# Convolution taps and the next head's preparation moved to other steps of a hybrid DeltaNet block

## What was changed

The keys' taps stand at levels 1a, 1c and 2a instead of 2a, 2c and 3a. The values' taps stand at 3c, 4a, 4c and 5a, one each, instead of two at 4a and two at 5a. The queries' taps stand at 4a and 4c instead of 4c and 5a. The keys' SiLU goes from 3a to 2a. Sums of squares, decays, window decays and key products go half a level sooner; VectorE's part of the key products is done behind the chain step of level 5a, ahead of that level's tap. In the third pass the projection products are dealt otherwise, with the same total of 88.

```diff
-PREP_AT = {"level3c": "sumsq_k", "level4a": "decay", "level4c": "decay_win", "level5a": "kk", "level6a": "sumsq_q"}
+PREP_AT = {"level3a": "sumsq_k", "level3c": "decay", "level4a": "decay_win", "level4c": "kk", "level6a": "sumsq_q"}
 ...
 FILL = (
     (10, 10, 10, 10, 10, 8, 10, 8, 8, 6, 4, 4, 6),
     (10, 10, 10, 10, 10, 8, 10, 8, 8, 6, 4, 4, 6),
-    (10, 10, 10, 8, 8, 4, 8, 6, 8, 6, 2, 4, 4),
+    (10, 10, 10, 10, 10, 6, 8, 6, 6, 4, 2, 3, 3),
     (6, 6, 6, 6, 4, 4, 0, 0, 0, 0, 0, 0, 0),
 )
 ...
-TAPS = {"level2a": "kk", "level2c": "k", "level3a": "k", "level4a": "vv", "level4c": "qq", "level5a": "vvqq"}
-SILU_K_AT, SILU_QV_AT = "level3a", "level5a"
+TAPS = {"level1a": "kk", "level1c": "k", "level2a": "k", "level3c": "v", "level4a": "vqq", "level4c": "vqq", "level5a": "v"}
+SILU_K_AT, SILU_QV_AT = "level2a", "level5a"
+COUPLING_AT = CHAIN_STEPS[11]
 ...
                     elif step in CHAIN_STEPS:
                         if h:
                             chain(h - 1, step)
-                        if h + 1 < HEADS:
-                            conv_taps(dve, h + 1, due, taken)
-                        due = ""
-                    elif step in PREP and h + 1 < HEADS:
+                        if step == COUPLING_AT and h + 1 < HEADS:
+                            prep(h + 1, "kk")
+                        if step != "chain0":
+                            if h + 1 < HEADS:
+                                conv_taps(dve, h + 1, due, taken)
+                            due = ""
+                    elif step in PREP and step != "kk" and h + 1 < HEADS:
                         prep(h + 1, step)
```

## The program it belongs to

```python
qkv = jax.nn.silu(causal_dwconv(qkv_raw, conv_w))      # four taps
k = l2norm(heads(k))
gamma = jnp.exp(jnp.where(incl, diff, -jnp.inf))       # decays
kk = jnp.einsum('bhnid,bhnjd->bhnij', k, k)            # key products
a_mat = jnp.where(strict, kk * beta[..., :, None] * gamma, 0.0) + jnp.eye(CHUNK)
sol = lax.linalg.triangular_solve(a_mat, rhs, lower=True, unit_diagonal=True)
...
def step(S, inp):                                      # the chain over the chunks
    v_new = u_c - jnp.einsum('bhck,bhkv->bhcv', w_c, S)
    ...
    S = S * gl_c[..., None, None] + jnp.einsum('bhck,bhcv->bhkv', kd_c, v_new)
```

## Where the time went without the edit

| | before |
|---|---|
| time, median of 3 runs | 425.27 us (422.95 to 426.78) |
| the profiled execution's own time | 426.0 us |
| span of its slowest core, core 0 | 424.3 us |
| spans of the 8 cores | 415.2 to 424.3 us |
| TensorE matmul busy | 379.4 us (89%) |
| VectorE busy | 240.5 us (57%) |
| ScalarE busy | 173.9 us (41%) |
| GpSimd busy | 149.2 us (35%) |
| 70 to 270 us: TensorE, VectorE busy | 179.25 us, 124.46 us |

### Profiler output for the unedited kernel

One profiled execution on the slowest core, in us unless ns is written; L12 is line 12 of the kernel. 1 busy time (PEld: TensorE's weight loads), 2 busy tenths in 40 slices (PEclk: granted clock), 3 DMA queues, 4 the chain that ended last, 5 costly groups with the idle time before them and its releaser, 6 DMA issues.

```text
span 424.3 us, 7393 instructions; the slowest of 8 cores (415.2 to 424.3 us)
## 1 busy us (share of the span) xinstructions
PE 379.4 (89%) x2922; PEld 324.1 (76%) x2922; DVE 240.5 (57%) x509; ACT 173.9 (41%) x301; POOL 149.2 (35%) x157
## 2 busy tenths in 40 slices
PE   0799997989699998998978798989999999999994
PEld 0557865867577676876878687989999999999993
DVE  5997997575856669466864546424433333323333
ACT  2873365155440545306433043215443444344444
POOL 9323356731709026420310420002444333444340
PEclk9999999899999999899979989999888888888988
DMA  7931100005500021000499802500897777878001
GB/s 201 312 127 52 50 2 21 30 0 163 235 2 2 2 99 51 2 2 0 141 305 323 322 3 67 185 0 2 297 287 267 253 271 273 282 283 294 26 0 50
DMA packets 13170, 56.02 MB, mean 132 GB/s; under 512 B 1744, under 2 KB 3024, under 8 KB 10064
## 3 DMA queue, kind: packets, MB, share of 16 engines
q1 hardware_dynamic: 12848, 55.40, 37.9%
q10 hardware_dynamic: 288, 0.16, 0.3%
HBM read 55.03 MB, written 0.52 MB: 131 GB/s over the span
## 4 chain that ended last, share of the span: by engine, by line
PE 65%; DVE 13%; issue 7%; DMA 7%; ACT 5%; POOL 2%; SPq 0%; DVEq 0%; ACTq 0%; POOLq 0%
PE ps L1751 22%; PE ps L1451 14%; DMA stage<-in_w_in 4%; PE ps L1567 3%; PE ps L1729 3%; DMA big<-in_xT 3%; PE ps L1731 3%; PE ps L1733 3%; DVE rstd_row L965 2%; DVE kv L398 2%; PE ps L1525 2%; PE ps L1377 2%; PE ps L1409 2%; PE ps L1537 1%; PE ps L1468 1%
## 5 line engine op out<-in xcount | busy, mean ns | idle before, releaser
L1751 PEld LDWEIGHTS ps<-kv,ring 128*128 128x128 f32 x704 | 95.3, 216 | 1.7
L1751 PE MATMUL ps<-kv,ring 128*128 128x130 f32 x704 | 95.4, 302 | 0.0
L624 POOL TENSOR_TENSOR slab_lo<-ring,slab_hi 128x1024 fp32r<-128x1024 f32 x22 | 51.9, 2358 | 107.0 <-ACT slab_hi L871 107.0
L1290 DVE SCALAR_TENSOR_TENSOR raw<-ps,cols,raw 128x128 f32<-128x128 f32 x88 | 30.9, 351 | 71.2 <-ACT raw L881 69.7
L1451 PE MATMUL ps<-xw_hi,slab_hi 128*128 128x512 f32 (+1 forms) x120 | 49.3, 411 | 0.0
L1451 PE MATMUL ps<-xw_hi,slab_lo 128*128 128x512 f32 (+1 forms) x120 | 48.0, 400 | 0.0
L1451 PE MATMUL ps<-xw_lo,slab_hi 128*128 128x512 f32 (+1 forms) x120 | 47.7, 398 | 0.0
L881 ACT ACTIVATE raw<-ps,cols 128x128 f32<-128x128 f32 x44 | 20.1, 457 | 52.1 <-PE ps L1751 52.1
L513 POOL TENSOR_TENSOR slab_lo<-stage,slab_hi 128x256 fp32r<-128x256 f32 x24 | 18.4, 797 | 57.9 <-ACT slab_hi L640 57.9
L785 ACT ACTIVATE t<-ps 128x256 f32<-128x256 f32 x24 | 9.2, 384 | 59.4 <-PE ps L1377 59.1
L1451 PE MATMUL ps<-xwn,stage 128*128 128x146 f32 x176 | 28.2, 310 | 5.3 <-DMA stage<-in_w_in 5.3
(11 more groups left out here) (307 smaller groups left out, 707.7 us busy)
## 6 DMA issues: line engine op xcount, KB each, us to landing
ring<-in_w_up SPq DMA_DIRECT2D x22, 1024.0 KB, 7.2
ring<-in_w_down SPq DMA_DIRECT2D x22, 512.0 KB, 8.1
stage<-in_w_in SPq DMA_DIRECT2D x20, 512.0 KB, 5.6
big<-in_xT SPq DMA_DIRECT2D x8, 512.0 KB, 12.7
big<-in_w_out SPq DMA_DIRECT2D x1, 2560.0 KB, 13.1
big<-in_w_out SPq DMA_DIRECT2D x1, 1024.0 KB, 5.3
xwn<-in_xT SPq DMA_DIRECT2D x1, 520.0 KB, 3.7
big<-in_w_out SPq DMA_DIRECT2D x1, 512.0 KB, 3.9
```

What stands on the lines that cost most here:

```text
L624: pool_.tensor_tensor(down_lo[:, g % 2, :], ring_down(g), down_hi[:, g % 2, :].bitcast(F32), ALU.subtract)\
L1290: dve.scalar_tensor_tensor(y, bank(up_bank(g, e))[:, LEAD - tap:WIN - tap], cols[:, c + LEAD - tap:c + LEAD - tap + 1], y, ALU.mult, ALU.add)\
L1751: last = pe.matmul(bank(up_bank(g, e))[:, 0:WIN], ring_up(g)[:, e, k, :], h2[:, k, :], start=(k == 0), stop=(k == KT - 1))
```

## On the chip

The kernel now needs 2.9% less time.

The kernel after took 412.52 us (412.23 to 412.75, 4 runs) and the kernel before 424.81 us (422.95 to 426.78, 4 runs). The ratio is 0.971, with a 95% interval of 0.9664 to 0.9755.

A forecast was written before the change was run, and what follows sets the result against it. TensorE was taken to set the pace while the inverses are built, mostly waiting for VectorE or ScalarE where it stops. Gains 5.0 + 2.3 + 0.8, less 1.5 and 1.0, gave 5.6 us: 419.5 us predicted, range 413.5 to 424.5 us.

The forecast's parts named there:

- Level five: VectorE's level-five update of the inverse (L1216): both TensorE waits for it, 5.0 us together, should go.
- the sum of 4.5 us that leaves the stretch: VectorE before the level-five update: 3.12 - 1.56 of value taps, 1.57 of query taps, 1.33 us idle for decays leave.
- Clock: TensorE's granted clock: a little comes back, 0.5 to 1 us, entered in the sum as 0.8 us.
- Keys' sums: TensorE's three waits for the keys' sum of squares, 2.8 us: most goes as keys' taps end sooner, say 2.3 us.
- New waits at levels four a and four c: Each of these levels takes a value and two query taps; 1.5 us of new waits allowed as loss.
- The last passes' slabs: Last pass's 5.3 us of waits for weight slabs: not shortened by moving products forward; 1 us of growth allowed.

## Looking back

### Why the prediction came out too small

**What happened.** The direction was right and the size was not: 5.8 us were forecast, 12.3 us measured. The main cause of the gain is the update of the inverse at level five in the first two passes, for which TensorE had waited 5.1 us in the mean of the cores and now waits 0.8 us. From step 5c to the end of the pass the first lost 4.2 and the second 2.0 us, 6.2 of the 9.6 us by which the mean core got shorter; for this part the prediction had 5.0 us and 0.8 us of clock.

**The step that failed** is the rest of the sum. The prediction took off 1.0 us for longer waits for weight slabs and 1.5 us for new waits at levels four a and four c; the third and fourth pass got 2.0 us shorter instead (1.1 us in a second execution of the kernel after, on another chip), and at those two levels no such wait came. And it had no term for the slowest core, which sets the time and had stood further above the mean before than after.

**Why it took two moves.** The coupling matrix of the next head stands ahead of the level-five update on VectorE, and needed both the convolution taps before it and GpSimd's decays. Before, on core 0, the first pass had the taps done at 110.5 us and the decays at 111.8 us, and the second both within 0.2 us of each other (164.5 and 164.3 us). With the value and query taps dealt out alone, TensorE's wait stayed at 4.0 us and VectorE stood idle 3.4 us for the decays. With the preparation and the keys' taps moved alone it stayed at 4.8 us. Sizes are compared here by the mean span of cores of like clock, those whose mean granted clock was above 0.96 in an execution. Against the kernel that has only the third pass's products dealt anew, the taps brought 1.5 us, the preparation 3.5 us, and both with the coupling ahead 8.0 us: 3.0 us (error 0.6) are the pair's alone. The kernels stood on two chips, on which the kernel before had 405.5 and 405.2 us. In the first two passes by themselves the three numbers are 1.5, 2.3 and 7.6 us.

**Level five, forecast as 5.0 us: right in mechanism, with one part unseen.** The prediction named taps and decays both, and the sum of 4.5 us that leaves the stretch. It did not see why the decays come sooner by so much. They moved not by half a level only: on GpSimd they changed places with the split of a weight slab, and begin at 97.9 instead of 107.9 us. With that exchange alone undone, cores of like clock took 4.7 us more and the coupling began at 108.6 instead of 105.9 us on core 0. That the decays came soon enough was luck, as far as the prediction goes.

**Clock, forecast as 0.5 to 1 us: 1.7 us behind this wait, 1.0 to 1.7 us over all four passes.** Windows of core 0 before, level five of the first pass (TensorE's busy time is the first after the length, the granted clock the third number from the end):

```profile
110.00:114.50 4.50, 1.70 (x14) 1.05 (x6) 3.13 (x6) 2.86 (x4) 3.06 (x5) 1.00 0.52 210
114.50:118.50 4.00, 3.59 (x31) 2.53 (x34) 3.18 (x6) 1.16 (x3) 0.54 (x1) 0.57 0.02 4
```

and after:

```profile
105.00:109.00 4.00, 4.00 (x45) 3.04 (x46) 3.97 (x6) 2.29 (x4) 2.26 (x3) 1.00 0.86 297
109.00:113.00 4.00, 3.22 (x43) 2.04 (x42) 3.77 (x8) 3.50 (x6) 1.11 (x1) 1.00 0.23 89
```

Before, TensorE was idle for most of 4.5 us and then had a granted clock of 0.57 over 4 us; 8 of 8 cores show such a fall there before, and none after. A fall costs 4.0 x (1 - 0.57) = 1.7 us of a busy TensorE, paid right behind the wait of 3.2 us, so that this wait costs half as much again as its own length. Steps 6a and 6c of the first pass, which hold no such wait, shrank by 1.25 and 0.3 us. Over the four passes together a core was granted half speed for 12.8 us before and for 9.4 us after (10.7 us when the kernel after was run again on another chip), the third pass having more of it than before; half of the difference is 1.7 (1.0) us. The Trainium skill, in "TensorE: Matmul & The Clock Gate", section "HAM oscillation — how this bites in real kernels", describes a loop in which each wait for data is followed by a stretch at the lower clock; the trace agrees, with the lower clock of 0.5 behind this wait on every core. Behind the shorter wait of the second pass, 1.8 us, the clock fell on 1 of 8 cores.

**Keys' sums, forecast as 2.3 us: about right.** All 2.8 us of that wait are gone, 1.7 us in the first two passes and 1.1 us in the third. The stretch from step 2a to step 5c of the first two passes got shorter by 0.7 and 0.9 us, new waits in it counted.

**New waits at levels four a and four c, allowed as 1.5 us: none came there, and 1.4 us came elsewhere.** They were a guess with no row behind it. On core 0 the taps of 1.75 and 1.57 us behind the update of 4c ran while TensorE did key products and projection products, and in the first two passes TensorE has no wait of more than 0.3 us for VectorE at these levels. But a keys' tap of level 1c now stands on VectorE ahead of an evacuation (L1194) for which TensorE waits at level 2a: 0.8 and 0.6 us in the first two passes in the mean of the cores (1.2 and 0.6 us in the second execution). Before, its waits at the same kind of product had been 0.4 us in the two passes together. So the size of the allowance was near by luck, and its place and its taps were not the ones named.

**The last passes' slabs, allowed as 1.0 us lost: the sign was wrong.** TensorE's waits for slabs did not grow: 4.7 us in the mean of the cores before, 4.5 us after, 4.4 us in a second execution. The prediction put them all in the last pass; 2.2 of the 4.7 us stood in the third. The new deal of products alone took 2.3 us off cores of like clock, and 1.8 us off passes three and four together, with slab waits of 3.4 us. With the full change these two passes lost 2.0 us (1.1 us in the second execution), and of that up to 1.1 us is the third pass's wait for the keys' sum. So the prediction was out by 1 to 3 us here, and how much of it the deal brings in the full change is open. It had reasoned from the wait for slabs as a fixed end, without looking at when the loads are issued.

**The slowest core, not in the sum.** The mean core got 9.6 us shorter, the time 12.3 us. Before, the slowest core stood 5.9 us above the mean of the eight (424.3 against 418.4 us), after 1.9 us (410.7 against 408.8). Of the 5.9 us, 3.3 stood in the four passes (188.3 against 185.0 us), where this core was granted half speed for 20.5 us and the mean core for 12.8 us, and 2.1 in the MLP, which the change does not touch (124.9 against 122.8 us from the first product of the split up-projection to the end). On another chip the same pair gave 10.9 us, and single cores of like clock 10.3 us. So some 2 us of the 12.3 are most likely how the clock fell on the cores in the kernel before, and not its structure; why it fell so is open.

### What to carry to other kernels

Where an instruction waits for two producers that end nearly together (here 1.3 us apart in one pass and 0.2 us in the next), moving one of them buys little more than the gap between them; look up both ends in every pass before pricing a move, and move both. Look also at what the moved work now stands in front of: the keys' taps brought 1.4 us of new waits at the level they moved to. In kernels whose engines all follow one list of steps, read what a moved step passes on every engine: here the exchange on GpSimd, which no line of the diff shows, was worth 4.7 us. Count a wait of TensorE that is long enough to lose the clock with its slow stretch, and compare kernels on single cores of like clock where the slowest of eight decides the time.

### What was not expected of the hardware

The same four decays took 2.81 us on GpSimd while VectorE stood idle (in the first pass of two of the runs: with the value and query taps dealt out alone, and with the decays put back behind the split) and 2.9 to 4.8 us beside VectorE's work; 4.80 us in the second pass before, where VectorE was busy for 4.73 us of them. A key or value tap took 1.27 to 1.29 us where GpSimd was idle, and up to 1.95 us where GpSimd was at work already. GpSimd's mask of the coupling matrix took 1.15 us before and 2.13 us after, where it begins just behind the start of a tap. So a gate on one of the two engines gets later when work is put beside it on the other. The Trainium skill, in "SBUF — State Buffer", section "Who interferes with whom", says that a VectorE instruction with two SBUF inputs contends with a GpSimd instruction that reads SBUF; the taps, decays and masks are such instructions, and their durations agree.

Through the MLP, where TensorE was busy 20.00 of 20 us in each window of core 0 from 300 to 400 us, the granted clock stood at 0.81 for long stretches on all 8 cores of the first chip, on some cores of the second, and on almost none of the third. The kernel before thus took 424.8, 425.6 and 409.7 us on the three.
